# A fused layer on eight cores: query convolutions placed behind the recursion of the triangular inverse, one weight unit held back, and seven places for the query weights

**Profiler page.** The page is one execution under the profiler, slowest core; times in us unless marked ns, Lnnn a source line. Parts: engine busy times, 40 slices in busy tenths (PEclk is TensorE's granted clock), DMA queues, the critical chain, the costliest instruction groups (busy, mean ns, idle before and its releaser), DMA issues.

```text
span 779.4 us, 13725 instructions; the slowest of 8 cores (765.5 to 779.4 us)
## 1 busy us (share of the span) xinstructions
PE 713.0 (91%) x5311; PEld 603.0 (77%) x5311; DVE 455.6 (58%) x1107; ACT 277.4 (36%) x461; POOL 88.5 (11%) x102
## 2 busy tenths in 40 slices
PE   3488899999999999599798999999999999999998
PEld 0157898877878888599797999998777777366987
DVE  0654776756997997587851114665787733556222
ACT  4157334632452532011232233444544424333100
POOL 0155112000110100021100000000211121000000
PEclk9999999999999999799898999999999999999999
DMA  8992223241254443766976553117441120400285
GB/s 251 283 276 76 86 65 114 74 115 27 59 112 99 79 91 64 230 173 190 258 171 184 157 116 56 55 55 234 131 175 40 48 89 8 136 1 1 74 274 167
DMA packets 113184, 95.37 MB, mean 122 GB/s; under 512 B 29456, under 2 KB 105616, under 8 KB 112864
## 3 DMA queue, kind: packets, MB, share of 16 engines
q1 hardware_dynamic: 110384, 84.84, 39.6%
q0 software_dynamic: 2736, 9.67, 4.3%
HBM read 87.52 MB, written 6.97 MB: 121 GB/s over the span
## 4 chain that ended last, share of the span: by engine, by line
PE 65%; DVE 16%; DMA 5%; issue 4%; ACT 3%; SPq 3%; DVEq 2%; ACTq 0%
PE PS L788 14%; PE PS L811 12%; PE PS L990 7%; PE PS L1128 4%; PE PS L775 4%; DVE region L1537 3%; PE PS L931 2%; PE PS L927 2%; PE PS L1091 2%; DMA region<-in_w_ada 2%; PE PS L1063 2%; DMA region<-in_w_in 2%; SPq L662 2%; PE PS L925 1%; DVE region L1731 1%
## 5 line engine op out<-in xcount | busy, mean ns | idle before, releaser
L788 PE MATMUL PS<-region,region 128*128 128x512 f32 x768 | 177.9, 391 | 0.8 <-DVE region L1528 0.8
L788 PEld LDWEIGHTS PS<-region,region 128*128 128x128 f32 x768 | 143.1, 188 | 32.3 <-issue 1.7
L811 PE MATMUL PS<-Hq,region 128*128 128x133 f32 (+1 forms) x832 | 109.1, 293 | 13.0 <-DVE region L1537 8.4
L811 PEld LDWEIGHTS PS<-Hq,region 128*128 128x128 f32 x832 | 105.3, 203 | 14.3 <-issue 8.6
L990 PE MATMUL PS<-region,region 128*128 128x512 f32 x384 | 92.4, 395 | 3.6 <-DVE region L1784 2.0
L990 PEld LDWEIGHTS PS<-region,region 128*128 128x128 f32 x384 | 70.7, 188 | 21.6 <-issue 5.3
L1537 DVE SCALAR_TENSOR_TENSOR region<-PS,tab,region 128x133 f32<-128x133 f32 (+3 forms) x72 | 70.1, 973 | 5.4
L1128 PE MATMUL PS<-region,region 128*128 128x133 f32 x384 | 45.5, 277 | 2.7 <-DMA region<-in_w_o_mla 1.6
L2000 POOL TENSOR_TENSOR region<-region,region 128x512 fp32r<-128x512 f32 x16 | 22.9, 1434 | 213.4 <-ACT region L1398 213.4
L1128 PEld LDWEIGHTS PS<-region,region 128*128 128x128 f32 x384 | 44.3, 189 | 3.5 <-DMA region<-in_w_o_mla 2.1
L775 PE MATMUL PS<-region,region 128*128 128x296 f32 x240 | 35.3, 308 | 1.5 <-ACTq L1188 1.5
(11 more groups left out here) (306 smaller groups left out, 1115.7 us busy)
## 6 DMA issues: line engine op xcount, KB each, us to landing
region<-in_w_in SPq DMA_DIRECT2D x20, 1024.0 KB, 8.3
region<-in_w_in SPq DMA_DIRECT2D x24, 512.0 KB, 5.2
region<-in_w_ada SPq DMA_DIRECT2D x16, 512.0 KB, 10.2
region<-in_x SPq DMA_DIRECT2D x8, 512.0 KB, 11.2
region<-scratch_gcum POOLq DMA_DIRECT2D x8, 512.0 KB, 5.7
region<-in_w_ada SPq DMA_DIRECT2D x4, 1024.0 KB, 6.0
region<-scratch_latT SPq DMA_DIRECT2D x16, 256.0 KB, 2.7
region<-in_w_o_dn SPq DMA_DIRECT2D x4, 1024.0 KB, 7.7
```

Of the source, the lines that this page charges most:

```text
L788: last = pe.matmul(PS[:, 2 * (u % 2) + b], w[u % 2][:, k], x[:, k, 512 * b:512 * b + 512], start=(k == 0 and first), stop=(k == KD - 1 and ...
L811: x = pe.matmul(PS[:, n % 4, 0:HQ - lo], w[:, k, P * half:P * half + P], Hq[:, k, lo:HQ], start=(k == 0), stop=(k == KD - 1))
```

**Old kernel.**

| | us |
|---|---|
| median of 3 runs (lowest, highest) | 779.9 (778.81, 792.83) |
| the profiled execution, own time | 781.22 |
| its span on the slowest core (core 6) | 779.4 |
| spans of the eight cores | 765.5 to 779.4 |
| TensorE busy | 713.0 (91%) |
| VectorE busy | 455.6 (58%) |
| ScalarE busy | 277.4 (36%) |
| GpSimd busy | 88.5 (11%) |
| lines of the Q chunks (L811), TensorE busy, 832 instructions | 109.1 |
| share of the chain that ended last: TensorE, VectorE, DMA | 65%, 16%, 5% |
| chain from 349.87 to 353.35 (`qs`), from 358.76 to 360.44 and from 362.36 to 364.14 (`qk`) | 3.5, 1.7, 1.8 |

**Reference program.**

```python
h = _rms(x, p['norm_gain']) * (1 + scale[:, None, :]) + shift[:, None, :]
(qkv_raw, z_a, beta_raw, alpha_raw, q_raw, ckv_raw, kr_raw, z_b, g_a, g_b) = _split_in(h @ p['w_in'])
...
qkv, conv_new = _short_conv(qkv_raw, conv_buf, p['w_conv'])      # 4 taps, then silu
q = _l2norm(q.reshape(B, T, DN_HEADS, DN_DK)) * (DN_DK ** -0.5)
...
L = jnp.where(tri_strict, jnp.einsum('bnhid,bnhjd->bnhij', kb, kc) * decay, 0.0)
tinv = lax.linalg.triangular_solve(eye + L, jnp.broadcast_to(eye, L.shape), left_side=True, lower=True)
w = tinv @ (kb * eg[..., None])
u = tinv @ (vc * bc[..., None])
attn = jnp.einsum('bnhid,bnhjd->bnhij', qc, kc) * decay
```

**Change tried.** The eight query chunks are copied raw from PSUM by ScalarE (`raw_q`), and a new job `qc` convolves one of them on VectorE and applies silu in place; the jobs `qc` are spread among `g1` to `f2`. The jobs `qs`, `qk` and `qe` come behind that, among the `f` jobs. All eight parts of `inv` stand together from the first Q chunk on. The key products `kk` and what belongs to them come one C chunk later. The units of the query heads (`Q_QN`, `Q_QR`) come before those of the gates. Seven places hold the query weights: the three of before and four in the room of the high part of h (`wx` at `A0`), used by units 3 to 6 and 9 to 12, until the inverse tiles are written there. Unit 18 is asked for only when the job `("g3", 1)` is made; the load of the outer corners `N12` follows it. The loads of the inverse blocks and of the inner corners, and the zeroing of parts of the inverse tiles on GpSimd, are at other places in the list. A few semaphores are merged.

```diff
@@ -84,16 +84,27 @@
 Q_UNITS = [("w_in", 256, [(0, 256 * i)]) for i in range(4)] \
     + [("w_in", 256, [(0, COL_ZA + 256 * i)]) for i in range(4)] \
     + [("w_in", 256, [(0, COL_ZB + 256 * i)]) for i in range(4)] \
-    + [("w_in", 256, [(0, COL_G + 256 * i)]) for i in range(8)] \
     + [("w_in", P, [(P * j, COL_Q + QH * (2 * i + j)) for j in range(2)]) for i in range(4)] \
     + [("w_in", ROPE, [(ROPE * j, COL_Q + QH * (4 * i + j) + HD) for j in range(4)]) for i in range(2)] \
+    + [("w_in", 256, [(0, COL_G + 256 * i)]) for i in range(8)] \
     + [("w_ada", 256, [(0, 2 * D + 256 * i)]) for i in range(4)]
 NQU = len(Q_UNITS)
 NQC = 2 * (NQU - 4)
-Q_ZA, Q_ZB, Q_G, Q_QN, Q_QR = 8, 16, 24, 40, 48
+Q_ZA, Q_ZB, Q_QN, Q_QR, Q_G = 8, 16, 24, 32, 36
 NG = 4
 NINV = 8
-OUTER_UNIT = 17
+HELD_UNIT = 18
+N_EXTRA = 4
+FIRST_EXTRA = (3, 9)
+LAST_EXTRA = FIRST_EXTRA[-1] + N_EXTRA - 1
+
+
+def unit_place(i):
+
+    for first in FIRST_EXTRA:
+        if first <= i < first + N_EXTRA:
+            return 3 + i - first
+    return (i + 1) % 3 if i > LAST_EXTRA else i % 3 if i < 3 else i - 7
 SUB = 32
 HALVED = ("kx", "vx", "ks", "yy", "st")
 N_SLOT = 3
@@ -114,22 +125,22 @@
             order.append(("lt", 0))
         if t >= N_EARLY:
             order.append(("lt", t - 2))
-    extra = {0: [("lt", 6), ("dec", 0)], 1: [("lt", 7), ("gc", 0)], 2: [("gt", 0)], 4: [("ss", 0)], 5: [("sx", 0)]}
-    extra[8] = [("ss", 1)]
-    extra[9] = [("sx", 1)]
+    extra = {0: [("lt", 6), ("dec", 0)], 1: [("lt", 7), ("gc", 0)], 2: [("gt", 0)], 5: [("ss", 0)], 6: [("sx", 0)]}
+    extra[9] = [("ss", 1)]
+    extra[10] = [("sx", 1)]
     for h in range(H):
-        extra.setdefault(5 + h, []).append(("df", h))
-        extra.setdefault(6 + h, []).insert(0, ("kk", h))
-    extra[14] = [("xl", 0), ("inv", 0)]
+        extra.setdefault(6 + h, []).append(("df", h))
+        extra.setdefault(7 + h, []).insert(0, ("kk", h))
     for u in range(2 * H):
         order.append(("C", u))
         order += extra.get(u, [])
     order.append(("Cend", 0))
-    extra = {9: [("inv", 1)], 10: [("inv", 2)], 11: [("qs", 0)], 12: [("inv", 3)], 13: [("qk", 0)], 14: [("qk", 1), ("inv", 4)],
-             15: [("inv", 5), ("inv", 6), ("inv", 7)], 16: [("qe", 0)], 17: [("nb", 0)]}
-
-    late = [[("xt", 0), ("xt", 1)], [("xt", 2), ("xt", 3)], [("g1", 0), ("g1", 1)], [], [("g2", 0)], [("g2", 1), ("s0", 0)], [], [("g3", 0)], [("g3", 1)], [], [("f1", 0), ("f1", 1)], [], [("f2", 0), ("f2", 1)], [],
-            [("f3", 0), ("f1", 2)], [("f3", 1), ("f1", 3)], [("f2", 2), ("f2", 3)], [("f3", 2), ("kx", 0), ("vx", 0)], [("f3", 3)]]
+    extra = {n: [("inv", n)] for n in range(NINV)}
+    extra[NINV] = [("nb", 0)]
+
+    late = [[("xt", 0), ("xt", 1)], [("xt", 2), ("xt", 3)], [("g1", 0), ("g1", 1)], [("qc", 0)], [], [("g2", 0), ("g2", 1), ("qc", 1), ("qc", 2)], [], [("g3", 0), ("qc", 3)], [("g3", 1), ("qc", 4), ("qc", 5)], [],
+            [("f1", 0), ("f1", 1), ("qc", 6), ("s0", 0)], [], [("f2", 0), ("f2", 1), ("qc", 7)], [],
+            [("f3", 0), ("f1", 2)], [("f3", 1), ("f1", 3), ("qs", 0)], [("f2", 2), ("f2", 3)], [("f3", 2), ("qk", 0), ("qk", 1), ("kx", 0), ("vx", 0)], [("f3", 3), ("qe", 0)]]
     for t in range(NT - 1):
         late.append([("ks", t), ("kx", t + 1), ("yy", t), ("vx", t + 1)] + [("oo", 0)] * (t == NT - 2) + [("st", t)])
     late += [[("ks", NT - 1), ("on", 0)], [("yy", NT - 1), ("uk", 0), ("ul", 0), ("oo", 1), ("uk", 1)], [("st", NT - 1)], [("uk", 2), ("uk", 3), ("on", 1)]]
@@ -308,6 +319,7 @@
     raw = [raw_first.get(u, raw_ring[u % N_RAW]) for u in range(2 * H)]
     WH, WL = ([at(W0 + 2048 + 2048 * s + 1024 * part, KD, P, dt=F32R) for s in range(2)] for part in range(2))
     wq = [at(W0 + 2048 * s, KD, 256) for s in range(N_SLOT)]
+    wx = [at(A0 + 2048 * s, KD, 256) for s in range(N_EXTRA)]
     gate_rows = at(W0 + 6144, 4, 256)
     UVH = at(W0, KR, D, dt=F32R)
     ksq, kn = at(W0 + 4096, D), at(W0 + 5120, D)
@@ -337,14 +349,14 @@
     ATA, ATB = at(DD + 8488, H, QA), at(DD + 8488 + H * QA, H, QB)
     gcT = at(DD + 7168, P)
 
-    cvq = at(DD, 2, TQ)
-    qsq = at(DD + 320, H, TQ)
+    raw_q = at(QALL - H * HQ, H, HQ)
+    qsq = at(QS + 4 * H * TQ, H, TQ)
     Xt_twice = at(DD + 3072, 4 * SUB, SUB)
     Xt = Xt_twice[:, 0:2 * SUB].rearrange("p (s j) i -> p s j i", s=2)
     Xtmp = at(DD + 2048, 2, D // 2)
     N12 = at(DD + 3072, NT, H, CHUNK)
     Nb = at(DD, NT, H, SUB)
-    B1, Pb = ([at(x, NT // 2, H, SUB) for x in (DD + 7168, DD + 2048)] for _ in range(2))
+    B1, Pb = ([at(x, NT // 2, H, SUB) for x in (W0 + 6144, DD + 2048)] for _ in range(2))
     A1, Pm = ([at(DD + 1024 + 1024 * slot, 2, H, CHUNK) for slot in range(2)] for _ in range(2))
     gq = at(DD + 7168, H, TQ)
     S, Z = at(DD, H, P), at(DD + 1024, H, P)
...
@@ -501,6 +509,14 @@
         return PS[:, q:q + 2].rearrange("p b n -> p (b n)")
 
 
+    def query_bank(n):
+
+        return 4 + 2 * (TURN[("kk", H - 2)] % 2) + n - 2 if n in (2, 3) else n % 4
+
+    def read_until(job):
+
+        return s_sr[TURN[job] % 2], 2 * (TURN[job] // 2 + 1)
+
     def quarters(x):
 
         return x.rearrange("p (c n) -> p c n", c=4)
...
@@ -586,29 +602,33 @@
                 sp.wait_ge(s_hq, KD)
             if u == N_RAW + 1:
                 sp.wait_ge(s_l, NT)
-                sp.dma_start(part_sums, a["part_constants"][:, 0:2 * P]).then_inc(s_ps, 16)
+                sp.dma_start(part_sums, a["part_constants"][:, 0:2 * P]).then_inc(s_tab, 16)
             if u >= N_RAW:
                 sp.wait_ge(s_wlo, u - N_RAW + 1)
-            if u >= H + 3:
-                sp_key_products(sp, u - H - 3)
+            if u >= H + 4:
+                sp_key_products(sp, u - H - 4)
             sp.dma_start(raw[u], w_in[:, :, D + P * u:D + P * u + P]).then_inc(s_raw[u % N_RAW], 16)
-        for h in range(5, H):
-            sp_key_products(sp, h)
+        sp_key_products(sp, 4)
+        sp_key_products(sp, 5)
         for i, (name, width, parts) in enumerate(Q_UNITS):
-            if i == OUTER_UNIT:
-                sp.wait_ge(s_sd, made(("xt", 3)))
+            if i in (1, 2):
+                sp_key_products(sp, 5 + i)
+            if i == HELD_UNIT:
+                sp.wait_ge(s_sd, made(("g3", 1)))
+            if i == HELD_UNIT + 1:
                 sp.dma_start(N12[0:CHUNK], scr["outer"]).then_inc(s_n12, 16)
             if i == NQU - 1:
                 sp_early_u(sp)
             if i == 0:
                 sp.wait_ge(s_wlo, 2 * H - 1)
-            elif i < N_SLOT:
-                sp.wait_ge(s_chunk, 2 * H - N_SLOT + 1 + i)
+            elif i < FIRST_EXTRA[0] + N_EXTRA:
+                sp.wait_ge(s_chunk, min(2 * H, 2 * H - N_SLOT + 1 + i))
             else:
-                sp.wait_ge(s_qc, chunks_before(i - N_SLOT + 1))
+                before = max(j for j in range(i) if unit_place(j) == unit_place(i))
+                sp.wait_ge(s_qc, chunks_before(before + 1))
             source = a[name][0].rearrange("(k p) n -> p k n", p=P)
             for to, lo in parts:
-                sp.dma_start(wq[i % N_SLOT][:, :, to:to + width], source[:, :, lo:lo + width]).then_inc(s_q[i % N_SLOT], 16)
+                sp.dma_start(unit_weights(i)[:, :, to:to + width], source[:, :, lo:lo + width]).then_inc(s_q[unit_place(i)], 16)
         sp.wait_ge(s_S, 2 * NT)
         sp.dma_start(o["delta"], S).then_inc(s_so, 16)
         sp.dma_start(o["conv"], edge[:, :, :]).then_inc(s_so, 16)
...
@@ -688,6 +708,9 @@
         name = ("w_o_dn", "w_o_mla", "w_out")[i // 4]
         sp.dma_start(wq[(i + 2) % N_SLOT], a[name][0].rearrange("(k p) n -> p k n", p=P)[:, :, 256 * (i % 4):256 * (i % 4) + 256]).then_inc(s_w[i % N_SLOT], 16)
 
+    def unit_weights(i):
+        return (wq + wx)[unit_place(i)]
+
     def chunks_before(unit):
 
         return 2 * unit if unit <= NQU - 4 else NQC + unit - (NQU - 4)
@@ -697,7 +720,7 @@
 
     def unit_loaded(i):
 
-        return 16 * sum(pieces[j] for j in range(i % N_SLOT, i + 1, N_SLOT))
+        return 16 * sum(pieces[j] for j in range(i + 1) if unit_place(j) == unit_place(i))
 
     @block.sync
     def _(sp):
@@ -791,24 +814,25 @@
 
     def pe_Q(pe, n):
         i, half = unit_of(n)
-        pe.wait_ge(s_q[i % N_SLOT], unit_loaded(i))
-        if n < 4:
-            pe.wait_ge(s_conv, 2 * H - 1 + n // 2)
-            if n == 0:
-                pe.wait_ge(s_hq, KD)
-        elif n - 4 < Q_ZA:
-            pe.wait_ge(s_qcv, n - 3)
-        else:
-            pe.wait_ge(s_qev, n - 3 - Q_ZA)
-        w = wq[i % N_SLOT]
+        pe.wait_ge(s_q[unit_place(i)], unit_loaded(i))
+        if n == 0:
+            pe.wait_ge(s_conv, 2 * H - 1)
+            pe.wait_ge(s_hq, KD)
+        if n == 2:
+            pe.wait_ge(*read_until(("kk", H - 2)))
+        if n == 6:
+            pe.wait_ge(s_conv, 2 * H)
+        if n >= 4:
+            pe.wait_ge(s_qev, n - 3)
+        w = unit_weights(i)
         if n >= NQC:
             for k in range(KD):
                 c = k % 4
```

(112 more changed lines are left out.)

**After the run.** Run time went up by 1.2%.

| | before | changed |
|---|---|---|
| median, us (8 runs each) | 781.21 | 789.1 |
| lowest, us | 778.35 | 787.74 |
| ratio, 95% interval | 1 | 1.0122 (1.009 to 1.0154) |
| mean of the eight cores' spans, us | 772.4 | 778.1 |

The change makes the kernel slower by 1.2%, where 770 us had been forecast. The slowest core of the profiled execution is now core 5, with a span of 785.8 us.

A forecast was written before the change was run, and what follows sets the result against it. The prediction took the recursion as the new bound, ending near 371 us, with weights at 370 to 374 us too. From 779.9 us it took 15 us won and added 5 us given back: 770 us, range 761 to 780.

The forecast's parts named there:

- The start of the transposes: First inverse transposes on TensorE: forecast to start near 372 us, 22 us earlier than before.
- The waits taken out: TensorE ahead of the transposes: the 8.4 us wait for the last convolution goes; seven places let weights run ahead.
- the new weight limit: Query weights for TensorE: a 1 MB unit must arrive every 3.7 us, so 27 chunks end at 370 to 374 us.
- new bound: Recursion ahead of the transposes: blocks land near 331 us, it costs about 40 us and ends near 371 us.
- The 15 us that should be left after the first stage: Up to the transposes: 22 us earlier start, less 7 us of query jobs moved behind them, leaves 15 us gained.
- The held unit: Unit 18, asked for after the second g3 job: 5 us given back as idle time and slow clock.
- "Zero net" for everything else behind the transposes: Among the joins: query convolutions on VectorE and zeroing on GpSimd were left at zero net.
- The rival for a slower kernel: Seven loads delay inverse blocks to about 345 us, recursion ends at 385, total about 784 us; no chance of its own.

**Why the prediction was wrong.**

- **The main cause.** The change wins 16.4 us between the first query chunk and the first transposes of the inverse (73.5 to 57.1 us, mean of the cores), and gives back 17.1 us between the first f1 product and the scan (39.4 to 56.5 us) and 5.6 us around the joins before that. What makes it slower is above all the price of the query norms and key products (`qs`, `qk`) behind the recursion. With most of their products left out, the changed kernel fell from 1.2% slower than the kernel before to 0.1% slower (ratio 1.0014, 0.9992 to 1.0036), a gain of 8.4 us, give or take some 3; with the same products left out where they stood before, that kernel did not get faster (777.5 us at best of four runs, against 774.4 us at best and 777.6 us as the median of the kernel before beside it). Now they stand where TensorE itself is the bound. Before, they stood in a stretch with waits for weights and for the recursion: leaving them out made it 4.2 us shorter (73.5 to 69.3 us), and the joins behind it took 7.6 us more (36.3 to 43.9 us from xt to f1), 2.8 us of it as idle time of TensorE for which the profile shows no wait (3.0 to 5.8 us). Why the joins then take longer is not shown.
- **The start of the transposes: near.** Forecast near 372 us, by counting on the slowest core; it is 375.7 us on the slowest core and 372.2 us as a mean. The waits taken out and the new weight limit were as described: 8.4 us for the convolution gone, 6.6 us for weights on the slowest core, the DMA engines at a share of 1.00 and 282 to 289 GB/s.
- **The recursion: not the new bound that it was forecast to be.** Its blocks landed at 328.6 us (forecast 331) and its last copy ended at 365.1 (371) on the slowest core, 10.6 us before the transposes. It bounds nothing; the weights, named as the second bound at the same time, do.
- **The 15 us that should be left after the first stage: too large.** The forecast took 22 us from the slowest core of the kernel before, less 7 for the jobs moved. That core gained 18.5 us (393.9 to 375.4); the mean of the cores gained 16.4 from the first query chunk on, as the transposes had come after 73.5 us there and not after 77.4. So 9.4 us were left, not 15.
- **The held unit: size about right, meaning incomplete.** Unit 18 is asked for only behind the second g3 job, and 5 us were forecast for idle time and slow clock; TensorE idles 3.8 to 6.8 us for it on the cores. But with the unit asked for at once and nothing else changed, the kernel stayed at 1.0119, as TensorE then idled 6.4 us in and between the joins g2 and g3 without a wait that the profile shows, instead of 1.3 us there and 5.0 us for the unit. Its price depends on what stands around it: with the query jobs put ahead of the recursion again, the ratio was 1.0194 with the hold and 1.0089 without it, with intervals that lie apart. The extra idle time goes with weight loads in flight: the DMA engines are near idle during g3 in the changed kernel (shares of 0.01 to 0.03 from 399 to 408 us on core 5) and near full during the longest of these stalls with the hold undone (1.12 and 1.03 from 390 to 396 us on core 7), though a stall of 1.0 us stands there at a share of 0.00, from 405 to 408 us. That it is the loading of TensorE's own instructions fits these short instructions, 128 to a job, but was only argued. The Trainium skill, "DMA: Bandwidth & Descriptors", section "Queues, rings and completion order", has each DMA engine take turns between the queues that it has work for, a row of the runtime with its refills among them. The trace does show an instruction queue beside the weights (five packets, 0.08 MB from 384 to 414 us on core 7 with the hold undone); that TensorE waited for it, no run here shows.
- **"Zero net" for everything else behind the transposes: the step that failed.** The forecast counted 7 us for the moved query jobs and nothing around them. The stretch from f1 to the scan grew by 17.1 us, 10 more than that. One part is a wait of 2.7 us, since ScalarE squares the queries only behind two evictions of f3 and f1; squaring them two chunks earlier gave 2.5 us of this stretch back (56.5 to 54.0). The larger part is the clock, some 7 us as an estimate (17.1 less 7.0 for the jobs and 2.7 for the wait): it is at 0.66, 0.50 and 0.67 in the three windows of 10 us from 440 us on the slowest core, where the kernel before has 1.00. There a chunk of sixteen instructions takes 3.9 us instead of 1.98, and sixty-four products of f2 take 7.1 us instead of 3.9.
- **What keeps the clock low: settled in part.** Before it fell, TensorE had the wait of 2.7 us and then the sixteen products of `qs`, with one moving column each. Moving the squares ahead kept the low clock (0.56, 0.50 and 0.58 on its slowest core, with TensorE busy throughout). Taking the products out kept the wait and a shorter low stretch (0.83 in 440 to 450 us, 1.00 after it, slowest core; 0.69 to 0.99 and 0.83 to 1.00 on the eight). Either alone was followed by a low stretch; with the products in place it was the longer one on the slowest core, through f2 and f3. With neither there, the query jobs being ahead of the recursion again and the unit asked for at once, the clock was 1.00 from 440 to 470 us on all eight cores and f1 to scan took 39.4 us, so the joins f2 and f3 do not lower it by themselves. What in the narrow products keeps it down stays open.
- **The rival for a slower kernel named the wrong place.** It was seen as late inverse blocks (345 us) and a recursion that ends at 385 us, with 784 us. The side was right, the cause not: the blocks came at 328.6 us, and TensorE never waited for the recursion. It did so only when the query convolutions were put ahead of it again: xt then came 73.8 us after the first chunk, and the kernel was 1.9% slower than before. Even that wait is in part a copy of the recursion that took 4.4 us instead of 1.23 beside GpSimd's zeroing.

**What to carry to other kernels.**

Before a job is moved off a congested stage, ask what it costs where it stands: work that fills another engine's wait can be free, and becomes full price, here more than its length, once it stands where its own engine is the bound. When a wait is taken out of one stage, price the same engine's next stage too, with the clock behind every gap and behind every job of narrow products, on each core and not only on the slowest. And if undoing a hold wins nothing, look for the idle time in another form before calling the hold harmless, and undo it once more after its neighbours have moved: here it won nothing in one order of the jobs and some 8 us in another.

**What the runs showed of the hardware.**

- A busy TensorE does not by itself return to the high clock: with the squares ahead, it was busy for 30 us (10.00, 10.00 and 9.99 us of three windows of 10 us) at granted clocks of 0.56, 0.50 and 0.58, while it ran the last products of `qs`, then f2, f3, `qk` and single chunks. On the seven other cores of the same run the highest of the three windows was at 0.96 to 1.00.
- TensorE's idle time without a visible wait goes with other DMA traffic: 1.3 us in and between g2 and g3 with the weight queue held, 6.4 us with it running, for the same instructions; with the query jobs ahead of the recursion 2.3 and 5.2 us.
- VectorE and GpSimd can hold each other up: a copy of 128x2048 elements on VectorE took 1.23 us in both kernels, and 4.4 us where it started 0.2 us behind a memset of 64x4096 on GpSimd (3.51 us), on 15 of 16 cores of two runs; its end lay 1.1 us behind the memset's (390.25 and 389.16 us). On the sixteenth it started 0.1 us ahead of the memset, took 1.23 us, and the memset took 4.59. That the copy waited for the memset is read from these times and was not tested.
- Each change of ScalarE's table between the convolved queries (silu) and the gates (sigmoid) takes 1.28 us; on core 5 the changed kernel has five of them between 413 and 433 us, with silu and sigmoid in turn; behind three of them the activation starts within 0.1 us of the load's end. The Trainium skill, "ScalarE: Activation LUTs", section "What ACT_TABLE_LOAD costs", states about 1283 ns for the load, and this agrees; it adds a drain of about 1380 ns, which the gaps of this trace do not show, and here the measurement decides.
